# An eighth place for the gate and up matrices, paid for with a smaller descriptor scratch

### Which function is being tuned?

```python
def hierarchical_moe(h, w_group, b_group, w_expert, b_expert, w_gate, w_up, w_down):
    ...                                   # router: top-1 of 4 groups, top-2 of its 8 experts
    def expert_step(acc, p):
        wg, wu, wd, ge = p
        z = jax.nn.silu(ht @ wg) * (ht @ wu)
        return acc + ge[:, None] * (z @ wd), None
    y, _ = lax.scan(expert_step, jnp.zeros_like(ht), (w_gate, w_up, w_down, gates.T))
...
for i in range(DEPTH):                    # DEPTH = 2
    hn = rms_norm(h, norm1_g[i])
    mix = rwkv7_time_mix(hn, ...) if i % 2 == 0 else conformer_conv(hn, ...)
    h = h + mix
    hn = rms_norm(h, norm2_g[i])
    h = h + hierarchical_moe(hn, ...)
return rms_norm(h, final_g)
```

### Which lines change?

RING goes from 7 to 8, so that one more expert's gate and up matrices can be resident. The new place needs 4096 words of each partition. The scratch for descriptors is cut from 16384 to 2048 bytes, `big` grows by 3700 words, and the rest comes from letting two router tables of 256 words share memory with a third that is written later. The new place lies just below the last region (`own_region`) and is used by nothing else, so in layer 0 it can be filled during the first mixer.

The places are dealt out anew: `h` becomes place 3 instead of 6 (its last expert is 27 as before), above_all becomes place 6, the new one is place 7. Two of SP's early requests follow from that: up(6) takes the place of up(3) in the list, and up(7) is added, in layer 0 behind `sp_finite` and in layer 1 behind up(6). Nine semaphores of the convolution are replaced by ones of the first mixer that are no longer used, with their counts carried on; no wait is added or taken away by that.

```diff
-RING = 7
+RING = 8
 DOWN_RING = 7
+IN_H = 3
...
-        big = sb("big", [P, 43980])
+        big = sb("big", [P, 47680])
...
-        ring_up.append(top.take(2, C, F_EXP))
+        above_all = top.take(2, C, F_EXP)
         stage_base = top.at
         last_region = big.shape[1] - C * T
+        own_region = last_region - 2 * C * F_EXP
+        ring_up.append(Arena(h_place).take(2, C, F_EXP))
         ring_up.append(Arena(big, last_region).take(2, C, F_EXP))
         ring_up.append(Arena(conv_w1).take(2, C, F_EXP))
-        ring_up.append(Arena(h_place).take(2, C, F_EXP))
+        ring_up.append(above_all)
+        ring_up.append(Arena(big, own_region).take(2, C, F_EXP))
...
-            sp_load_up(m, sp, RING - 1)
+            sp_load_up(m, sp, IN_H)
 
-        LAST_IN_H = max(range(RING - 1, N_EXP, RING))
+        LAST_IN_H = max(range(IN_H, N_EXP, RING))
...
             sp_finite(sp)
+            sp_load_up(moe[0], sp, RING - 1)
             for q in range(1, PAIRS - 2):
...
-                 self.product_ready, self.pool_tap, self.pooled_ready, self.diagonal_ready,
-                 self.pe_tapped) = (sem("conv_" + n) for n in (
...
+                self.pooled_ready = Turn(rw.var_read, PAIRS)
...
             sp_moe_params(moe[0], sp)
-            sp_load_both(moe[0], sp, 3)
+            sp_load_up(moe[0], sp, 6)
+            sp_load_down(moe[0], sp, 3)
...
             sp_load_both(moe[1], sp, 1)
-            sp_load_up(moe[1], sp, 3)
+            sp_load_up(moe[1], sp, 6)
+            sp_load_up(moe[1], sp, RING - 1)
...
-    nc = _bacc.Bacc("TRN2", target_bir_lowering=False, num_devices=1)
+    nc = _bacc.Bacc("TRN2", target_bir_lowering=False, num_devices=1, dynamic_dma_scratch_size=2048)
```

More of the change, by code:

```diff
@@ L227, in __init__ @@
                 self.gidx_f = m.take(TT)
-                self.in_group = m.take(TT, N_EXP)
-                self.el = m.take(TT, N_EXP)
+                chosen_from = m.take(2 * TT * N_EXP)
+                self.in_group, self.el = (chosen_from[:, i * TT * N_EXP:(i + 1) * TT * N_EXP].rearrange(
+                    "p (t e) -> p t e", e=N_EXP) for i in range(2))
                 self.emax = m.take(TT, 8)
@@ L234, in __init__ @@
                 self.picks = m.take(TT * N_EXP // 2).bitcast(bf16).rearrange("p (t e) -> p t e", e=N_EXP)
-                self.ranked = m.take(TT, 2, N_EXP)
+                self.ranked = chosen_from.rearrange("p (t k e) -> p t k e", k=2, e=N_EXP)
                 self.rank = m.take(TT, 2)
@@ L260, in __init__ @@
                 self.gather_at = m.take(N_PAIRS)
-                assert m.at <= last_region, m.at
+                assert m.at <= own_region, m.at
                 places = [ring_up[n].rearrange("p u c f -> p (u c f)") for n in (0, 1)]
                 self.back = [places[t // 2][:, t % 2 * 2 * D:(t % 2 + 1) * 2 * D] for t in range(TT)]
-                assert not {e % RING for e in range(SCATTERED, N_EXP)} & {0, 1, RING - 1}
+                assert not {e % RING for e in range(SCATTERED, N_EXP)} & {0, 1, IN_H}
                 self.last_rows = self.x[0].rearrange("p (j t) -> p j t", t=T)
@@ L2362, in pool_conv @@
             pool.sem_inc(pool_tick)
-            nc.gpsimd.memset(m.u[0][:, 0:PAD], 0.0).then_inc(m.fills_ready, 1)
-            nc.gpsimd.memset(m.u[1][:, 0:PAD], 0.0).then_inc(m.fills_ready, 1)
-            nc.gpsimd.memset(m.mean_of, 1.0 / D).then_inc(m.fills_ready, 1)
+            nc.gpsimd.memset(m.u[0][:, 0:PAD], 0.0).then_inc(m.fills_ready.sem, 1)
+            nc.gpsimd.memset(m.u[1][:, 0:PAD], 0.0).then_inc(m.fills_ready.sem, 1)
+            nc.gpsimd.memset(m.mean_of, 1.0 / D).then_inc(m.fills_ready.sem, 1)
             for q in range(C):
@@ L2437, in taps @@
                 pe.wait_ge(m.gated, q + 1)
-                pe.wait_ge(m.diagonal_ready, first + PE_TAPS[q])
+                pe.wait_ge(m.diagonal_ready.sem, m.diagonal_ready.by(first + PE_TAPS[q]))
                 for i in range(PE_TAPS[q]):
@@ L2442, in taps @@
                                             start=(i == 0), stop=(i == PE_TAPS[q] - 1))
-                last.then_inc(m.pe_tapped, 1)
+                last.then_inc(m.pe_tapped.sem, 1)
             def stay_busy(n):
@@ L2569, in finish @@
                     dve.wait_ge(m.tap, st.done(last))
-                    dve.wait_ge(m.pe_tapped, sum(1 for e in PE_TAPS[:q + 1] if e))
+                    dve.wait_ge(m.pe_tapped.sem, m.pe_tapped.by(sum(1 for e in PE_TAPS[:q + 1] if e)))
                     last = nc.vector.tensor_tensor(co, bank[TAP_BANK[q]], co, ALU.add)
```

43 lines of the change are left out of this document (24 added, 19 removed).

### What does the profiler show before the change?

The page is one execution under the profiler, slowest core; times in us unless marked ns, Lnnn a source line. Parts: engine busy times, 40 slices in busy tenths (PEclk is TensorE's granted clock), DMA queues, the critical chain, the costliest instruction groups (busy, mean ns, idle before and its releaser), DMA issues.

```text
span 1222.4 us, 29472 instructions
## 1 busy us (share of the span) xinstructions
PE 1145.7 (94%) x12520; PEld 627.1 (51%) x12520; DVE 529.3 (43%) x1004; ACT 425.6 (35%) x823; POOL 205.6 (17%) x234
## 2 busy tenths in 40 slices
PE   6999999999999999999997789999999999998785
PEld 5365555555555644555554445444554555554442
DVE  6756555564664511511111125899941511111125
ACT  5335355454453422211111124655443321111113
POOL 2000000000000000222221110788700122221110
PEclk9999999999999989999999999999999999999999
DMA  4017111011013078699999988226502899999996
GB/s 161 3 55 297 60 42 42 22 57 42 20 59 125 21 278 329 250 400 421 423 422 422 423 363 330 69 83 259 226 1 74 323 357 421 421 421 423 423 402 259
DMA packets 53779, 281.97 MB, mean 231 GB/s; under 512 B 14956, under 2 KB 17132, under 8 KB 36496
## 3 DMA queue, kind: packets, MB, share of 16 engines
q1 hardware_dynamic: 43952, 263.73, 53.7%
q0 software_dynamic: 9408, 16.32, 3.7%
q10 hardware_dynamic: 288, 0.03, 0.0%
HBM read 265.84 MB, written 30.41 MB: 242 GB/s over the span
## 4 chain that ended last, share of the span: by engine, by line
PE 73%; DMA 19%; DVE 3%; ACT 2%; issue 1%; SPq 1%; DVEq 0%
PE psum L1602 15%; DMA big<-in_moe_w_gate_up_dram 11%; PE psum L968 10%; PE psum L2136 9%; PE psum L2431 8%; PE psum L1783 6%; DMA h<-rows 5%; PE psum L981 4%; DMA h<-in_moe_w_gate_up_dram 3%; PE psum L1907 1%; PE psum L935 1%; PE psum L1772 1%; PE psum L2441 1%; PE psum L2407 1%; PE psum L1933 1%
## 5 line engine op out<-in xcount | busy, mean ns | idle before, releaser
L968 PE MATMUL psum<-big 128*64 128x256 f32 x1536 | 188.7, 388 | 25.9 <-DMA big<-in_moe_w_gate_up_dram 13.3
L1602 PE MATMUL psum<-big 128*128 128x512 f32 x384 | 191.1, 618 | 1.4 <-ACT big L1653 0.2
L968 PEld LDWEIGHTS psum<-big 128*64 128x64 f32 x1536 | 105.9, 138 | 90.6 <-issue 25.9
L1102 DVE SCALAR_TENSOR_TENSOR big<-psum,big 128x128 f32<-128x128 f32 x64 | 22.5, 351 | 299.9 <-ACT big L1052 299.9
L981 PE MATMUL psum<-big 128*64 128x512 f32 x512 | 120.9, 593 | 1.2 <-DMA big<-in_moe_w_down_dram 0.8
L2136 PE MATMUL psum<-big 128*128 128x512 f32 x256 | 116.2, 607 | 0.8 <-ACT big L2534 0.8
L888 POOL DMA_INDIRECT chosen<-big x60 | 59.8, 997 | 320.0 <-ACT big L1063 151.9
L1976 ACT COPY big<-psum 128x512 f32<-128x512 f32 (+1 forms) x112 | 69.2, 649 | 105.2 <-PE psum L1783 102.8
L2376 POOL TENSOR_TENSOR big<-big 128x512 f32<-128x512 f32 x76 | 96.7, 1272 | 36.0 <-ACT big L2516 25.5
L2431 PE MATMUL psum<-big,conv_w 128*128 128x512 f32 x224 | 96.5, 592 | 0.0
L1783 PEld LDWEIGHTS psum<-big 64*64 64x64 f32 x4096 | 71.5, 134 | 47.4 <-issue 46.4
(11 more groups left out here) (290 smaller groups left out, 1398.4 us busy)
## 6 DMA issues: line engine op xcount, KB each, us to landing
big<-in_moe_w_gate_up_dram SPq DMA_DIRECT2D x40, 2048.0 KB, 31.6
big<-in_moe_w_down_dram SPq DMA_DIRECT2D x64, 1024.0 KB, 30.6
conv_w<-in_moe_w_gate_up_dram SPq DMA_DIRECT2D x8, 2048.0 KB, 30.1
h<-in_moe_w_gate_up_dram SPq DMA_DIRECT2D x8, 2048.0 KB, 32.2
big<-in_moe_w_gate_up_dram SPq DMA_DIRECT2D x16, 1024.0 KB, 11.9
big<-in_rwkv_w_rkv_dram SPq DMA_DIRECT2D x24, 512.0 KB, 4.3
chosen<-h SPq DMA_DIRECT2D x8, 1024.0 KB, 12.4
conv_w<-in_conv_w_pw_dram SPq DMA_DIRECT2D x8, 1024.0 KB, 4.8
```

Source lines behind the costliest of these rows:

```text
L968: last = nc.tensor.matmul(o[half * SLOTS:(half + 1) * SLOTS, 0:F_EXP].rearrange("p (u f) -> p u f", u=2), m.xT[e // 2 % 2][:, c, (e % 2) * ...
L1602: last = nc.tensor.matmul(bank[b], m.w[:, n, c, :], x[:, c, :], start=(c == 0), stop=(c == C - 1))
```

### How fast was the old version?

| what | us |
|---|---|
| three runs: median (lowest to highest) | 1226.7 (1223.07 to 1227.12) |
| the profiled execution | 1224.12 |
| its span, first to last instruction | 1222.4 |
| PE busy | 1145.7 (94%) |
| mixture stage of layer 0, first expert to the fetched rows | about 512 to 735 |
| mixture stage of layer 1 | about 977 to 1200 |

### What happened to the run time?

The kernel now needs 0.58% less time.

| | before | after |
|---|---|---|
| median of the runs, us (lowest to highest, runs) | 1226.7 (1221.65 to 1228.93, 7) | 1218.46 (1216.29 to 1220.21, 7) |
| ratio | | 0.9942 [0.9922, 0.9963] |
| the profiled execution, us | 1224.12 | 1218.87 |
| its span, us | 1222.4 | 1217.1 |

The change makes the kernel 0.58% faster, 7.1 us by the ratio; the median is 1218.46 us where 1217 was forecast. The changed kernel repeats within 0.5 us; what differs is the median of the kernel before, which is 1223.2 to 1223.7 in all three later comparisons. The page of after stands against the earlier trace rows: the two stretches with a DMA share of 9 and some 422 GB/s are there as before, and POOL's queue still moves 9408 packets.

What follows compares the result with a forecast made beforehand. Transfers at 422 GB/s bound the late mixture stages; -4.97 + 1.0 in layer 0 and -4.97 + 0.5 in layer 1 make -8.4 us, 1215.7 from the profile or 1218.3 from the median; forecast 1217, range 1212 to 1223.5.

Steps and rivals of the forecast that it cites:

- What bounds the kernel: Late part of both mixture stages: transfers at 421 to 422 GB/s set the pace, PE idles 16.3 us, residual-row fetch closes.
- a sign of being wrong: End of each stage: prediction is wrong if `h<-rows` moves by less than 3 us a layer or something else closes it.
- The term of the bytes: Both mixture stages: 2 MiB fewer to move at 422 GB/s, 4.97 us less a layer, 9.9 us for both.
- the row of the semaphores and tables: Nine semaphores replaced one for one and router tables sharing memory: same instructions, so both cost nothing.
- The hole: Start of each stage: SP's queue gets nothing until 522.75; charged 1.0 us in layer 0, 0.5 in layer 1, bounds 0 and 3.6.
- Rival 1: Start of each stage: the gap in SP's requests costs 3.6 us, leaving 2.7 us gain together, 1222 to 1224 us; chance 0.12.
- the sign of the hole's price: Layer 0's stage start: the landing of down(8) tells what the gap in requests costs, 543.1 for none.
- Up(7) in the first mixer: Layer 0's first mixer: the extra 2 MiB delay the v load five us, to 132, before its need at 143.4; cost nothing.
- Rival 5: First mixer or a moved place: something the rows don't show is delayed, up to 5 us, 1227 to 1232; chance 0.02.
- The small scratch: POOL's queue in both stages: three transfers in flight fit, cost nothing; the rival, POOL held up, about 1570 us, chance 0.05.
- Expert 3 in `h`: Place `h`, both layers: expert 3 replaces 6, landing at 505.7 and needed at 529.3, 23.6 us to spare; cost nothing.
- PE's idle time: Late part of each stage: falls from 16.3 us to near 11 to 12 us, so transfers remain what is late.

Runs made afterwards that it cites:

- fewer: The kernel before, with expert 20's gate and up load cut to one sixteenth in both layers; 1214.06 us, ratio 0.9925.
- fewer4: The kernel before, with the gate and up loads of experts 17 to 20 cut to one sixteenth each in both layers; 1188.79 us, ratio 0.9710.
- again: The changed kernel run and profiled a second time, without edits; 1218.91 us, ratio 0.9965 to the kernel before.
- scratch: The kernel before with only the descriptor scratch cut to 2048 bytes; 1224.67 us against 1223.71, ratio 1.0006.
- scratch2: The kernel before with only the descriptor scratch cut to 2048 bytes, profiled a second time; ratio 1.0002.
- order: The changed kernel with up(9)'s halves requested ahead of down(7), and so on up to expert 16, in both stages; 1215.53 us, ratio 0.9940.
- pad: The kernel before with the 2048-byte scratch and an unused first tensor that puts every other tensor back at its old address; ratio 1.0003.
- late: The changed kernel with layer 0's up(7) requested at 245.35 us in the first mixer's loop instead of at 111 us; 1215.75 us, ratio 0.9941.
- spread: The changed kernel with layer 0's up(7) requested in four parts of 512 KB at four places of the first mixer's loop; 1216.67 us, ratio 0.9948.

### Why was the prediction right, and where it was off?

**What bounds the kernel: right.** The stages end with the fetch of the residual rows as predicted, PE idles beside full transfers, and fewer and fewer4 show that each byte less is worth its time at 422 GB/s, within 1.5 us a stage. The prediction had set itself a sign of being wrong, `h<-rows` moving by less than 3 us a layer. In layer 0 of after it moved by 2.1 us, so by its letter the sign is there; in again it moved by 4.6 (730.35 against 734.99). The mechanism does not fall with it: the stage itself is 4.5 and 4.6 us shorter, and the sign, counted from the start of the program, also took in the mixer's 2.4 us.

**The term of the bytes, -4.97 us a layer: right in the sum of both layers, too large in layer 1, where the reason stays open.** After against before gives -4.47 and -3.18. With the hole's measured price (1.0 and some 0.4 to 1.4) put back the bytes brought 5.4 to 5.5 and 3.6 to 4.6 us, 9.0 to 10.1 in all where 9.9 was forecast. Layer 1 lies below; against scratch and scratch2, which have the small scratch too, its stage is 4.6 and 4.2 us shorter. So the small scratch with the addresses that it moves, which the prediction put at nothing, may be a term of +1.1 to 1.5 us in layer 1. That is an inference, not shown: after's layout is a third one, and no run has after's rings with the old addresses. I had the row of the semaphores and tables at zero, "being the same instructions", and did not think of where things lie.

**The hole: right mechanism, right size.** Charged 1.0 and 0.5, bounds 0 and 3.6; measured 0.9 to 1.05 and 0.4 to 1.4. SP's timeline has the predicted gap: two halves, then nothing until 525.15, 8.55 us behind the first as in before. The reading that landings, not the mean rate, tell the price held. The share of 0.69 from 514 to 527 us is no measure of it, because after's stage begins only at 516.60. The first 30 us of each stage, of before, after and order:

```profile
514.19:544.19 30.00, 30.00 (x225) 16.81 (x223) 5.34 (x8) 6.76 (x15) 6.78 (x7) 1.00 0.98 367
```

```profile
516.60:546.60 30.00, 30.00 (x225) 16.83 (x223) 5.33 (x8) 6.75 (x15) 6.78 (x7) 1.00 0.95 345
```

```profile
513.77:543.77 30.00, 30.00 (x225) 16.80 (x223) 5.33 (x8) 6.75 (x15) 6.79 (x7) 1.00 0.98 368
```

By the share the hole costs some 0.03 of 30 us, 0.9 us of engine time, and by the rate 0.66 MB, 1.6 us at 422 GB/s; the stage of layer 0 lost 0.9 to 1.05. Rival 1 (3.6 us) falls. Down(7) and down(8), from their issues at 525.15 and 530.73, now need:

```profile
big<-in_moe_w_down_dram SPq DMA_DIRECT2D x1, 1024.0 KB, 5.6
...
big<-in_moe_w_down_dram SPq DMA_DIRECT2D x1, 1024.0 KB, 10.7
```

They land at 530.7 and 541.4. Down(8) needed 14.8 us before and landed at 543.1, so it did not come late even with its stage begun 2.4 us later. The landing that I named as the sign of the hole's price is a poor one: in the new order down(8) has less queued ahead of it. The length of the whole stage was what told.

**Up(7) in the first mixer, priced at nothing: wrong.** The reasoning looked for a transfer that would be late for its reader, and there it was right: the v load, issued at 114.00, took 18.0 us and landed at 132.0, as forecast, and PE had no wait for it.

```profile
big<-in_moe_w_gate_up_dram SPq DMA_DIRECT2D x1, 2048.0 KB, 19.5
...
big<-in_rwkv_w_rkv_dram SPq DMA_DIRECT2D x1, 512.0 KB, 18.0
```

What it missed is a reader that no row of a transfer names. The same window that served as proof of cover, a DMA share of 0.06 from 125 us on the earlier trace rows, was in use by PE's instructions, and filling it cost PE 1.1 to 1.6 us of pause. The mixer's whole +2.4 us is not up(7)'s price: again has the pause and no loss (514.13 against 514.19). Rival 5 had left room for something of that kind, up to 5 us, and gave it 0.02. L1609 of the third pair, forecast to stay near 143.4, started at 145.76, later by pause and clock. In layer 1, where 2 MiB more went ahead of the convolution, nothing was lost: the stretch between the stages is 243.96 us in both.

**The small scratch: harmless, as taken.** The transfers that POOL issues took 998 ns each and 9408 packets as before. "SBUF — State Buffer" of the Trainium skill counts 16 KiB as set aside for the ring of software-made descriptors, in "SBUF size: 192, 224, or 256?". Scratch and pad show that here 2 KiB do as well, within 0.2% of the time by their intervals. The prediction's estimate of 14 transfers took one of the two sets of 9 descriptors that the Trainium skill has for a transfer and engine (9 read and 9 write, "DMA: Bandwidth & Descriptors", "The descriptor swizzle"); no run shows how the space is shared, and what the runs bear out is only that two or three in flight fit.

**The rest.** Expert 3 in `h` cost nothing. PE's first pause of the late part moves from 635.13 to 649.74, but the profile puts both to "issue". The first one that it puts to a weight transfer, by PE's timeline of before and then of after, comes 14.7 us later, between one and two experts, as the prediction had it:

```profile
644.18 1.95 PE L968 MATMUL psum<-big 128*64 128x256 f32 x16 [2.15 <-DMA big<-in_moe_w_gate_up_dram]
```

```profile
658.88 3.23 PE L974 MATMUL psum<-big 128*64 128x256 f32 x16 [2.25 <-DMA big<-in_moe_w_gate_up_dram]
```

PE's idle time, forecast at 11 to 12 us a stage, came out at 11.2 and 15.1 in windows that compare with before's. Part of the split is TensorE's clock, 0.96 in layer 0's window and 1.00 in layer 1's: a PE that works longer on the same experts idles less. In the sum, -8.4 made 1215.7 of the profiled execution's 1224.1, and the profiled after took 1218.87. Of the 3.2 us between them +2.4 are the mixer, -0.5 layer 0's stage and +1.3 layer 1's. By the ratios the time fell by 7.1 us in the first comparison and by 4.3 in the second (again), so that the sum was 1 to 4 us too large. By the two stages alone it fell by 7.7 (after) and 7.8 (again). That the median, 1218.46, came out 1.5 us from the forecast of 1217 is in part luck: the forecast lay between two ways to count, the one from the median of the kernel before (1218.3) used a median that later comparisons put 3 us lower, and the stage of layer 1 fell short by 1.3 us.

**A better version?** Late, spread and order have medians 2.2 to 3.4 us below again's in the same comparison, but ratios (0.9940 to 0.9948) that don't differ from after's first one (0.9942). By their traces late saves 1.1 us of pause and order some 0.4 to 1 us in each stage; in the total that isn't told apart from after.

### What carries over to other kernels?

When a kernel's stage is closed by a queue that runs at one rate, count the bytes that the queue still has to move: a resident matrix more is worth its bytes at that rate, up to the point where the compute engine's idle time is used up. An empty stretch of DMA time is not free for a prefetch only because no reader of a transfer is near: this program's instructions come in through the same engines (q8 in the page of the DMA queues: 101 packets, 1.65 MB), and up(7) lengthened one pause of PE by 1.1 to 1.6 us. So look for pauses with the releaser "issue" before and after, and put a prefetch where there is none. And compare stages from their own first event to their own last one; the total of one profile mixes an effect of 4 us with clock and layout scatter of 2.

### What did the runs show of the hardware that I had not expected?

- PE's pause at an instruction fetch depends on the DMA load: 0.56 to 1.11 us with no transfer during it (eleven profiles), 1.93 to 2.48 us with the weight queue at 396 to 415 GB/s (after, again, order). The packet of 16 KB takes 0.93 to 0.95 us in all of them and PE goes on 2.21 to 2.45 us after its start; under load it starts 1.0 to 1.8 us later against PE's work.
- With all SBUF tensors moved by 14336 or 8192 bytes, or only the descriptor scratch made smaller, a transfer-bound stage of 221 us came out -1.8 to +1.5 us different with the same transfers in the same order. The cause was not found, and two of the three variants have one profile each.
- 2 to 3 indirect transfers in flight, about 102 packets each, ran as well from a scratch of 2048 bytes as from 16384.
- PE's matmuls took nothing from the transfers: in fewer4 PE was busy for 55.00 of 55 us beside 422 GB/s, the rate that before's transfers have while PE idles for 16.3 of 82 us.
